# Three PSUM banks in turn for 66 expert tiles of a PEER layer, with written-out loops

### Which function is being tuned?

```python
def peer(xn, w_query, sub_keys, u_tab, v_tab):
    ...
        q = (xc @ w_query).reshape(c, PEER_HEADS, 2, D_HALF)
        sc = jnp.einsum('chpd,hpkd->chpk', q, sub_keys).astype(jnp.float32)
        sv, si = lax.top_k(sc, PEER_TOPK)
        ...
        fv, fi = lax.top_k(cand, PEER_TOPK)
        idx = jnp.take_along_axis(cidx, fi, axis=-1)
        g = jax.nn.softmax(fv, axis=-1)
        u = u_tab[idx]
        a = jax.nn.gelu(jnp.einsum('chkd,cd->chk', u, xc).astype(jnp.float32), approximate=False)
        vv = v_tab[idx]
        return jnp.einsum('chk,chkd->cd', (g * a).astype(vv.dtype), vv)
```

### What was edited?

Tiles 0 to 65 of the expert stage write their hidden products to banks 0, 1 and 3 in turn; tiles from 66 on keep banks 0 and 1. The count of `gelu_done` starts at 3, so that tile e waits for the GELU of tile e - 3 up to tile 65 and of tile e - 2 from tile 66 on. Tile 2, the first in bank 3, waits until the last scores have been copied out of it, and the transposes of the picks wait for the GELU of tile 65. The loop of 17 turns on TensorE and the loop of 7 turns on ScalarE become straight code.

```diff
+        R0 = 66
+
+        def hid(e):
+            return ps[(0, 1, 3)[e % 3] if e < R0 else e % 2][:, 0:S]
...
-            act.sem_inc(gelu_done, 2)
-
-            def gelu(e0, i, k, each=4):
-                e = e0 + k
-                act.wait_ge(a_ready, each * i + (e + 2))
-                act.activation(GW[:, bass.ds(each * i + e, 1), :], ps[e % 2][:, 0:256], ACT.Gelu).then_inc(gelu_done, 1)
+            act.sem_inc(gelu_done, 3)
+
+            def gelu(e):
+                act.wait_ge(a_ready, e + 2)
+                act.activation(GW[:, e:e + 1, :], hid(e).unsqueeze(1), ACT.Gelu).then_inc(gelu_done, 1)
...
-            with act.Fori(0, 7) as i:
-                for k in range(8):
-                    u_high(7, i, k, 8)
-                    gelu(4, i, k, 8)
-                    if k == 1:
-                        act.wait_ge(topk_step, 46 * i + 20)
-                        act.activation(SCS, SC[:, bass.ds(i + 1, 1), :].rearrange("p a n -> p (a n)"), ACT.Copy).then_inc(scs_ready, 1)
+            for e in range(4, 60):
+                u_high(e + 3, 0, 0)
+                gelu(e)
+                if e % 8 == 5:
+                    act.wait_ge(topk_step, 46 * (e // 8) + 20)
+                    act.activation(SCS, SC[:, e // 8 + 1, :], ACT.Copy).then_inc(scs_ready, 1)
...
-            def hidden(e0, i, k):
-
-                e = e0 + k
-                pe.wait_ge(utl_ready, 4 * i + (e + 3))
-                pe.wait_ge(gelu_done, 4 * i + (e + 1))
+            def hidden(e):
+
+                pe.wait_ge(utl_ready, e + 3)
+                pe.wait_ge(gelu_done, e + 1 if e < R0 else e + 2)
                 for kk in range(KC):
                     for n, (w, xx) in enumerate(((UTH, XHI), (UTH, XLO), (UTL, XHI))):
-                        ins = mm(ps[e % 2][:, 0:S], w[e % 4][:, kk * P:kk * P + P], xx[:, kk, :],
+                        ins = mm(hid(e), w[e % 4][:, kk * P:kk * P + P], xx[:, kk, :],
                                  start=(kk == 0 and n == 0), stop=(kk == KC - 1 and n == 2))
...
-            with pe.Fori(0, 17) as i:
-                for k in range(4):
-                    hidden(0, i, k)
-            pe.wait_ge(sc_out, 2 + PH)
+            for e in range(68):
+                if e == 2:
+                    pe.wait_ge(sc_out, 2 + PH)
+                hidden(e)
             pe.wait_ge(pick, 4)
+            pe.wait_ge(gelu_done, 3 + R0)
             for a in range(3):
                 for t in range(TT):
                     ins = pe.transpose(ps[2 + a // 2][:, (a % 2) * S + t * P:(a % 2) * S + t * P + P], IDX[:, a, t * P:t * P + P], ident)
...
-            for k in range(4):
-                hidden(68, 0, k)
+            for e in range(68, E0):
+                hidden(e)
```

More of the change, by code:

```diff
@@ L1189, in gelu_here @@
                 act.wait_ge(a_ready, e + 2)
-                act.activation(ps[e % 2][:, 0:256], ps[e % 2][:, 0:256], ACT.Gelu).then_inc(gelu_ps, 1)
+                act.activation(hid(e), hid(e), ACT.Gelu).then_inc(gelu_ps, 1)
             def fill_ones(n):
@@ L1212, in _ @@
                 u_high(e + 3, 0, 0)
-                gelu(e, 0, 0)
+                gelu(e)
                 fill_ones((9, 12, 13, 0)[e])
             act.wait_ge(sc_out, 3 + PH)
-            with act.Fori(0, 7) as i:
-                for k in range(8):
-                    u_high(7, i, k, 8)
-                    gelu(4, i, k, 8)
-                    if k == 1:
-                        act.wait_ge(topk_step, 46 * i + 20)
-                        act.activation(SCS, SC[:, bass.ds(i + 1, 1), :].rearrange("p a n -> p (a n)"), ACT.Copy).then_inc(scs_ready, 1)
+            for e in range(4, 60):
+                u_high(e + 3, 0, 0)
+                gelu(e)
+                if e % 8 == 5:
+                    act.wait_ge(topk_step, 46 * (e // 8) + 20)
+                    act.activation(SCS, SC[:, e // 8 + 1, :], ACT.Copy).then_inc(scs_ready, 1)
             for e in range(60, 65):
                 u_high(e + 3, 0, 0)
-                gelu(e, 0, 0)
+                gelu(e)
                 if e < 64:
@@ L1998, in weigh @@
                 v.wait_ge(g_ps, c + 5)
-                v.wait_ge(gelu_done, 2 + E0 + tiles)
+                v.wait_ge(gelu_done, 3 + E0 + tiles)
                 ga = GW[:, :, 4 * c:4 * c + 4]
@@ L2007, in weigh_tile @@
                 tile_ = GW[:, e:e + 1, :]
-                v.tensor_tensor(tile_, ps[e % 2][:, 0:256].unsqueeze(1), tile_, ALU.mult).then_inc(gelu_done, 1)
+                v.tensor_tensor(tile_, hid(e).unsqueeze(1), tile_, ALU.mult).then_inc(gelu_done, 1)
             rows_i(0)
@@ L2607, in hidden_part @@
                     pe.wait_ge(utl_ready, e + 3)
-                    pe.wait_ge(gelu_done, e + 1)
+                    pe.wait_ge(gelu_done, e + 2)
                 for m in range(first, last):
@@ L2611, in hidden_part @@
                     kk = m // 3
-                    ins = mm(ps[e % 2][:, 0:S], w[e % 4][:, kk * P:kk * P + P], xx[:, kk, :], start=m == 0, stop=m == 23)
+                    ins = mm(hid(e), w[e % 4][:, kk * P:kk * P + P], xx[:, kk, :], start=m == 0, stop=m == 23)
                     if m == 23:
```

### Where does the old version spend its time?

How to read it: one execution, slowest core, us unless ns; L and a number is a source line. 1 busy time by engine, 2 the same in 40 slices (tenths; PEclk the granted TensorE clock), 3 DMA queues, 4 the chain that set the end, 5 groups by cost and what they waited for, 6 DMA issues and landing times.

```text
span 1722.3 us, 34331 instructions
## 1 busy us (share of the span) xinstructions
PE 1649.5 (96%) x11629; PEld 1524.4 (89%) x11629; DVE 1180.5 (69%) x2380; ACT 922.0 (54%) x1720; POOL 468.1 (27%) x374
## 2 busy tenths in 40 slices
PE   7999999999999988999999999999999999999998
PEld 5999788988988878988999999989999988888886
DVE  4785478887555556467647999978898755555554
ACT  2765523333446545465445444479898754445554
POOL 3000043342700000500005777776566400000000
PEclk9999999999999999999999999999999999999999
DMA  9656301013844324524844555555444466566553
GB/s 297 224 173 193 123 25 50 24 49 100 250 118 145 118 67 153 171 74 132 201 108 122 168 166 171 167 160 146 134 133 139 153 192 193 194 195 193 192 190 132
DMA packets 211808, 255.54 MB, mean 148 GB/s; under 512 B 15911, under 2 KB 193803, under 8 KB 211723
## 3 DMA queue, kind: packets, MB, share of 16 engines
q1 hardware_dynamic: 211723, 254.39, 48.6%
HBM read 253.29 MB, written 1.05 MB: 148 GB/s over the span
## 4 chain that ended last, share of the span: by engine, by line
PE 75%; DVE 11%; issue 4%; DMA 4%; ACT 3%; SPq 2%; DVEq 1%; ACTq 0%
PE ps L2084 21%; PE ps L2630 20%; PE ps L2612 9%; DMA raw<-in_u_experts 4%; PE ps L2600 3%; PE ps L2241 2%; PE ps L2104 2%; DVE raw L1855 2%; PE ps L2332 2%; PE ps L2252 2%; PE ps L2253 2%; SPq L547 2%; PE ps L2172 1%; PE ps L2408 1%; PE ps L2192 1%
## 5 line engine op out<-in xcount | busy, mean ns | idle before, releaser
L687 POOL TENSOR_TENSOR w_lo<-raw,w_hi 128x1024 fp32r<-128x1024 f32 x128 | 307.6, 2406 | 334.6 <-ACT w_hi L1163 334.6
L2084 PE MATMUL ps<-x_hi,w_hi 128*128 128x256 f32 x1088 | 313.5, 288 | 6.5 <-DVE x_lo L1395 4.0
L2084 PE MATMUL ps<-x_lo,w_hi 128*128 128x256 f32 x1088 | 308.6, 284 | 0.0
L2084 PE MATMUL ps<-x_hi,w_lo 128*128 128x256 f32 x1088 | 308.6, 284 | 0.0
L2043 DVE TENSOR_TENSOR w_lo<-raw,w_hi 128x1024 fp32r<-128x1024 f32 x124 | 152.0, 1226 | 143.3 <-ACT w_hi L1263 143.3
L1263 ACT ACTIVATE w_hi<-raw 128x1024 fp32r<-128x1024 f32 x124 | 131.6, 1061 | 168.0 <-PE ps L2630 168.0
L2084 PEld LDWEIGHTS ps<-x_hi,w_hi 128*128 128x128 f32 x1088 | 209.6, 193 | 11.5 <-issue 5.8
L2084 PEld LDWEIGHTS ps<-x_lo,w_hi 128*128 128x128 f32 x1088 | 209.7, 193 | 0.3 <-issue 0.2
L2084 PEld LDWEIGHTS ps<-x_hi,w_lo 128*128 128x128 f32 x1088 | 209.5, 193 | 0.0
L1163 ACT ACTIVATE w_hi<-raw 128x1024 fp32r<-128x1024 f32 x128 | 134.9, 1054 | 119.3 <-DVE raw L1855 119.2
L2575 PE MATMUL ps<-x_hi,w_hi 128*128 128x256 f32 x576 | 166.5, 289 | 10.5 <-ACT arena L1185 10.3
(11 more groups left out here) (402 smaller groups left out, 3875.0 us busy)
## 6 DMA issues: line engine op xcount, KB each, us to landing
raw<-in_u_experts SPq DMA_DIRECT2D x512, 128.0 KB, 2.7
raw<-in_v_experts SPq DMA_DIRECT2D x128, 512.0 KB, 4.3
arena<-in_ada_w SPq DMA_DIRECT2D x22, 1024.0 KB, 5.5
raw<-in_a_w_in SPq DMA_DIRECT2D x12, 1024.0 KB, 5.5
arena<-in_a_w_in SPq DMA_DIRECT2D x12, 1024.0 KB, 5.4
raw<-in_b_w_in SPq DMA_DIRECT2D x8, 1024.0 KB, 5.5
arena<-in_b_w_in SPq DMA_DIRECT2D x8, 1024.0 KB, 5.6
raw<-in_w_in SPq DMA_DIRECT2D x8, 1024.0 KB, 5.4
```

The lines of the kernel that those rows point to most:

```text
L687: pool.tensor_tensor(UTL[e], UT[e % 2], UTH[e].bitcast(F32), ALU.subtract).then_inc(utl_ready, 1)
L2084: ins = mm(o[:, b * S:b * S + S], w[:, slot, kk, b * P:b * P + P], xx[:, (kk + turn) % KC, :], start=(kk == 0 and n == 0), stop=(kk == k - ...
```

### How fast was the old version?

| What | Value |
|---|---|
| Time, median of three (range) | 1725.13 us (1723.96 to 1725.77) |
| Span of the profiled execution | 1722.3 us |
| TensorE matmul busy, whole span | 1649.5 us (96%) |
| VectorE busy, whole span | 1180.5 us (69%) |
| First to last matmul start of tiles 0 to 71 (L2575) | 920.7 to 1146.4 us |
| Matmul of L2575, x1728 | median 283 ns each, overlapping |
| In 985 to 1005 us: TensorE, VectorE, ScalarE, GpSimd busy | 19.00, 18.56, 9.45, 14.83 of 20 us |
| Granted TensorE clock, 905 to 1185 us | 1.00 |

### What happened to the run time?

Change in run time: +0.19%.

| | Before | After |
|---|---|---|
| Time, median of 12 (range) | 1725.12 us (1722.76 to 1728.12) | 1728.15 us (1725.49 to 1731.31) |
| Ratio, 95% interval | | 1.0019 (1.0012 to 1.0027) |
| Span of the profiled execution | 1722.3 us | 1726.5 us (this execution took 1728.21 us) |
| Start of tile 2's transpose | 920.29 us | 921.80 us |
| Start of the GELU that tile 71 waits for | 1143.05 us | 1147.82 us |

The kernel became slower, by 0.19% of 1725.12 us = 3.3 us (2.1 to 4.7 us); the two medians differ by 3.0 us. The two profiled spans differ by 4.2 us. Call lag the time by which a step starts later in the kernel after than in the kernel before. At tile 2 the lag is already 1.51 us, in code that the change does not touch; that is within the scatter of single executions, which differ by up to 5.4 us in the kernel before. From there to tile 71 the lag grows by 4.77 - 1.51 = 3.3 us.

What follows compares the result with a forecast made beforehand. The prediction took VectorE's transposes and the DMAs of `u_experts` to bound the stage, about 3.0 us a tile. Most of 10.3 us moves to another releaser: 1725.1 - 0.5 = 1724.6 us, 8 times in 10 between 1720.0 and 1727.5 us.

Steps and rivals of the forecast that it cites:

- TensorE's 10.3 us of waits for the GELU: TensorE, tiles 0 to 71: these waits are a symptom, most move to another releaser, and the end gains 0 to 1 us.
- the ring of VectorE's transposes and the DMAs of the expert tiles: Expert stage: transposes wait for DMAs into two raw buffers, 6.03 us a buffer, so about 3.0 us a tile.
- At tile 71 TensorE waits behind a transpose again: Tile 71 keeps two banks: TensorE loses its lead, waiting for a GELU behind a high part held by a transpose.
- TensorE has no part in that ring: Expert stage: TensorE, ScalarE's GELU and the PSUM banks do not set the pace; the average rate stays that of the transposes.
- The term that it put at nothing: Written-out loops: said only to take branches off two engines that wait anyhow, with no time for them in the sum.
- The slow rival: Longer code fetched beside expert tiles: 20 DMA waits each grow a tenth of 2.63 us, 5.3 us, 1730.4 us; over 0.2% slower 0.10.
- The fast rival: The ring hangs on TensorE somewhere: all 10.3 us come off, 1714.8 us; chance of over 0.2% faster 0.20.

### Why the prediction missed: it left the fetching of the longer code out of the sum

Predicted were 1724.6 us, within 1720.0 to 1727.5 us; 1728.15 us were measured. The main cause of the measured 1.0019 (1.0012 to 1.0027) is that TensorE's written-out loop is fetched during the stage, as 12 instruction blocks of about 16 KB more than before, and that the transfers of the expert tiles arrive later for it. VectorE, whose transposes feed the stage, waited 3.6 us longer for them between tile 2 and tile 69, and that stretch became 3.5 us longer. With only TensorE's loop written out and two banks kept, the kernel took 1.0023 (1.0013 to 1.0034) of the time before; with three banks and the loop put back it took 0.9994 (0.9985 to 1.0003).

- *TensorE's 10.3 us of waits for the GELU are a symptom of the feed.* Borne out. With the third bank the waits took GpSimd's name, 11.3 us, and the kernel with three banks and a loop gained nothing measurable.
- *The pace of the stage is the ring of VectorE's transposes and the DMAs of the expert tiles, about 3.0 us a tile.* Borne out in the main: the changed kernel falls behind at transposes that wait for such a DMA, and the rest follows. But 3.0 us was read at one place. Over tiles 2 to 69 of the kernel before the mean is 3.14 us a tile, and VectorE is busy for 194.8 of the 210.6 us, with top-k between the transposes, and waits 8.0 us for transfers; the DMAs pace it only where they come late. At tile 71 TensorE waits behind a transpose again, as forecast, with everything 4.77 us later in the profiles, of which 1.51 us were there by tile 2.
- *TensorE has no part in that ring.* This is the step that failed. It holds for TensorE's work and its banks, but its code is fetched by DMA while the expert tiles are, and the fetches hold up their transfers: in the changed kernel 56 transfers in flight with a block took 2.88 us to land on average, the other 231 took 2.55 us. The sum had no term for that, and said of the written-out loops only that they take branches off engines that wait anyhow. The term that it put at nothing measured 3.3 us (0.19% of 1725.12 us).
- *The slow rival: longer code, fetched by DMA beside the expert tiles, 5.3 us.* This is what happened. It was named but weighed too little: the range ended at 1727.5 us, below the measured time, and the chance for a loss of more than 0.2%, a line that the measured 0.19% just misses, was 0.10. Its size was guessed as a tenth of a transfer on each of 20 waits. It came otherwise: a few waits grew much and the rest hardly. After the block fetched at 1015 us the next transpose waited 1.31 us, against 0.23 us before; after three of the 14 blocks nothing grew.
- *The fast rival, that all 10.3 us come off.* Excluded by the kernel with three banks and the loop: at most 0.15%, 2.6 us, is within its interval.

The Trainium skill (Runtime: NRT & Kernel Launch, section "Instruction fetch mechanics") states that code is refilled in 16 KiB blocks through a DMA queue and that crossing a block is mostly hidden. The traces agree with the block, 0.20 MB in 12 packets. For TensorE itself they agree with the hiding too: around the 14 blocks its matmuls started at most 0.23 us apart, but for one of 0.50 us that waited for GpSimd. For the kernel it is not hidden, since the time grew by 0.23% with the written-out loop alone, and the measurement decides.

What stays open is how a block delays a transfer. It took 1.1 us of one of 16 DMA engines, which fits a transfer that cannot end before its share on that engine has moved; no run separates the engines. It also holds up the next issues: at nine of the 14 blocks one of SyncE's issues took 0.75 to 1.80 us instead of 0.32 us, and why is not shown. Adding 14 small copies, issued by ScalarE, to the stage of the kernel before did not settle it. Copies of 964 bytes already cost 1.0019 (1.0010 to 1.0028), without slowing the transfers in flight (2.70 us with a copy, 2.71 us without); there one SyncE issue took 0.2 us longer behind 13 of the 14, which is close to the 0.23 us that a copy cost. Copies of 16 KB cost 1.0030 (1.0017 to 1.0042), too close to that to price the bytes.

### What carries over to other kernels?

Before a loop is written out, look at what sets the pace of that stage: where it is a ring of small DMAs with little slack, the code is traffic too, and even an engine that only waits can slow the ring when its code has to be fetched. The queues of the profile that carry instructions show it: 14 packets against 2 here. A deeper buffer on an engine that waits for its feed changed here the name of the wait, not its length (11.3 us against 10.3 us). If a rotation asks for unrolling, unroll only to its period and keep the loop: twelve tiles a turn kept the three banks and cost nothing that could be measured.

### What did the runs show of the hardware that was not expected?

A loop on TensorE was not fetched again in its turns, neither with four tiles a turn nor with twelve: no instruction block between 946 and 1108 us in the kernel with five turns of twelve tiles, against one for about every five tiles in straight code.

An instruction block of 16 KB, one packet of about 1.1 us, held up transfers of 128 KB that were in flight with it: 2.88 us to landing on average against 2.55 us, and up to 3.91 us.

And 14 copies of under 1 KB, issued by ScalarE while SyncE issues the expert transfers, cost 0.19% or 3.3 us, about 0.23 us each; behind 13 of them one SyncE issue took 0.50 to 0.53 us instead of 0.32 us.
